# State products ahead of the key pairs, and filling products divided between both places of a level

## The diff under test

On TensorE, the first chunk's state products stand ahead of the key pairs instead of behind them, and on VectorE the state addition stands ahead of the two key evictions. In level 1 the products for U of head half 1 move behind D; in level 2 the output products with U move behind D; in level 3 and 4 one half of mv_tensor and of out_v_tensor moves behind D. No instruction is added or taken away.

```diff
--- before.py
+++ after.py
@@ -1330,10 +1330,11 @@
                 pair_vector(dve, m, 0, 1)
                 level0_vector(dve, m, 1)
                 flip_vector(dve, m, 1, 1)
+            if n >= 0:
+                state_vector(dve, n, 0)
+            if m < 8:
                 pair_vector(dve, m, 1, 0)
                 pair_vector(dve, m, 1, 1)
-            if n >= 0:
-                state_vector(dve, n, 0)
             for lv in range(1, NLV + 1) if m < 8 else ():
                 for hp in (0, 1):
                     y_vector(dve, m, lv, hp)
@@ -1405,24 +1406,23 @@
                              start=True, stop=True)
             i.then_inc(S("D_t"), 1)
 
-        def mv_tensor(pe, m):
+        def mv_tensor(pe, m, hp):
             pe.wait_ge(S("pair_ev"), 4 * m + 4)
             pe.wait_ge(S("tok_ev"), 3 * m + 1)
             pe.wait_ge(S("U_ev"), 4 * m)
             if m == 0:
                 pe.wait_ge(S("smp_r"), 4)
-            for hp in (0, 1):
-                for ht in range(4):
-                    for ck in (0, 1):
-                        mmul(bank[XB[hp]][half(ck), ht * CH:(ht + 1) * CH],
-                             PM[m % 2][half(ck), 1, hp, 0, ht, :], Vt[m % 2][half(ck), head(ht, hp)],
-                             start=ht == 0, stop=False, skip_group_check=True)
-
-        def out_v_tensor(pe, m):
+            for ht in range(4):
+                for ck in (0, 1):
+                    mmul(bank[XB[hp]][half(ck), ht * CH:(ht + 1) * CH],
+                         PM[m % 2][half(ck), 1, hp, 0, ht, :], Vt[m % 2][half(ck), head(ht, hp)],
+                         start=ht == 0, stop=False, skip_group_check=True)
+
+        def out_v_tensor(pe, m, part):
             pe.wait_ge(S("pair_ev"), 4 * m + 4)
             pe.wait_ge(S("tok_ev"), 3 * m + 1)
             pe.wait_ge(S("out_ev"), 2 * m)
-            for ht in range(4):
+            for ht in (2 * part, 2 * part + 1):
                 for ck, hp in quads():
                     mmul(bank[OB[ck]][half(hp), ht * CH:(ht + 1) * CH],
                          Vt[m % 2][half(ck), head(ht, hp)], PM[m % 2][half(ck), 1, hp, 1, ht, :],
@@ -1445,8 +1445,8 @@
                          stc[half(hp), ht, :], AR[n % 2][half(hp), 1, ht, half(ck)],
                          start=False, stop=False, skip_group_check=True)
 
-        def u_tensor(pe, n, ck):
-            for hp in (0, 1):
+        def u_tensor(pe, n, ck, hps=(0, 1)):
+            for hp in hps:
                 pe.wait_ge(S("T_made"), 12 * n + 11 + hp)
                 pe.wait_ge(S("X_ev"), 4 * n + 2 * ck + hp + 1)
                 for ht in range(4):
@@ -1496,12 +1496,12 @@
                 if m < 7:
                     pe.wait_ge(S("th_made"), 4 * (m + 2))
                 token_tensor(m, 0, lambda ht: z[:, ht, blk(m)])
+            if n >= 0:
+                state_tensor(pe, n, 0)
+            if m < 8:
                 pe.wait_ge(S("pair_ev"), 4 * m + 2)
                 pe.wait_ge(S("BK_made"), 2 * m + 2)
                 pair_tensor(m, 1)
-            if n >= 0:
-                state_tensor(pe, n, 0)
-            if m < 8:
                 pe.wait_ge(S("BKd_made"), 2 * m + 2)
                 pe.wait_ge(S("tok_ev"), 3 * m + 1)
                 token_tensor(m, 1, lambda ht: BKd[:, 0, ht, :])
@@ -1516,29 +1516,34 @@
                 pe.wait_ge(S("tok_ev"), 3 * m + 2)
                 y_tensor(pe, m, 1, 1)
             if n >= 0:
-                u_tensor(pe, n, 1)
+                u_tensor(pe, n, 1, (0,))
             if m < 8:
                 pe.wait_ge(S("tok_ev"), 3 * m + 3)
                 d_tensor(pe, m, 1, 0)
                 d_tensor(pe, m, 1, 1)
+                if n >= 0:
+                    u_tensor(pe, n, 1, (1,))
                 y_tensor(pe, m, 2, 0)
                 y_tensor(pe, m, 2, 1)
             if n >= 0:
                 state_tensor(pe, n, 1)
-                out_u_tensor(n, 1)
             if m < 8:
                 d_tensor(pe, m, 2, 0)
                 d_tensor(pe, m, 2, 1)
+                if n >= 0:
+                    out_u_tensor(n, 1)
                 y_tensor(pe, m, 3, 0)
                 y_tensor(pe, m, 3, 1)
-                mv_tensor(pe, m)
+                mv_tensor(pe, m, 0)
                 d_tensor(pe, m, 3, 0)
                 d_tensor(pe, m, 3, 1)
+                mv_tensor(pe, m, 1)
                 y_tensor(pe, m, 4, 0)
                 y_tensor(pe, m, 4, 1)
-                out_v_tensor(pe, m)
+                out_v_tensor(pe, m, 0)
                 d_tensor(pe, m, 4, 0)
                 d_tensor(pe, m, 4, 1)
+                out_v_tensor(pe, m, 1)
                 if 0 <= n < 6:
                     row_tensor(pe, n)
                 pe.wait_ge(S("T_made"), 12 * m + 10)
```

## The program it belongs to

```
def rwkv7_scan(state0, r, w, k, v, kk, a):
...
    def step(S, inp):
        r_t, w_t, k_t, v_t, kk_t, a_t = inp
        sa = jnp.einsum('bhvk,bhk->bhv', S, -kk_t)
        S = (S * w_t[:, :, None, :] + sa[..., None] * (kk_t * a_t)[:, :, None, :]
             + v_t[..., None] * k_t[:, :, None, :])
        return S, jnp.einsum('bhvk,bhk->bhv', S, r_t)
```

## Where the time went without the edit

| | us |
|---|---|
| median of 3 runs | 2658.6 (2655.45 to 2662.87) |
| the profiled execution | 2659.75 |
| its span | 2657.8 |
| TensorE busy in the span | 2531.9 (95%) |
| VectorE busy in the span | 1066.0 (40%) |
| stretch with the recurrence, 1107 to 1345 us | 238.0 |
| one round of its loop, 1191.93 to 1220.30 us | 28.37 |

### One profiled run, no edit

One profiled execution on the slowest core, in us unless ns is written; L12 is line 12 of the kernel. 1 busy time (PEld: TensorE's weight loads), 2 busy tenths in 40 slices (PEclk: granted clock), 3 DMA queues, 4 the chain that ended last, 5 costly groups with the idle time before them and its releaser, 6 DMA issues.

```text
span 2657.8 us, 48629 instructions
## 1 busy us (share of the span) xinstructions
PE 2531.9 (95%) x19691; PEld 2429.8 (91%) x19691; DVE 1066.0 (40%) x1897; ACT 491.9 (19%) x1019; POOL 1090.2 (41%) x863
## 2 busy tenths in 40 slices
PE   5999999999999999888898999789999999999997
PEld 5999999999999998688875999759999999999997
DVE  6332133213362375577664532524433223322323
ACT  4110011001130213333334210222211001100102
POOL 3444444444454453122256441014444444444442
PEclk8999999999999999899998999899999999999999
DMA  3111111111114112000224221331111111111112
GB/s 115 46 45 48 47 45 46 48 48 45 40 51 131 44 31 68 1 4 4 91 96 134 71 76 56 111 123 55 45 44 47 48 48 44 46 48 48 45 38 76
DMA packets 209600, 152.61 MB, mean 57 GB/s; under 512 B 10962, under 2 KB 194869, under 8 KB 208840
## 3 DMA queue, kind: packets, MB, share of 16 engines
q1 hardware_dynamic: 206584, 137.40, 17.1%
q10 hardware_dynamic: 2416, 13.45, 1.4%
q0 software_dynamic: 480, 0.05, 0.0%
HBM read 136.83 MB, written 14.04 MB: 57 GB/s over the span
## 4 chain that ended last, share of the span: by engine, by line
PE 91%; DVE 4%; ACT 2%; issue 2%; POOL 1%; DMA 0%; SPq 0%; DVEq 0%; ACTq 0%
PE bank L453 26%; PE bank L455 25%; PE bank L454 25%; PE bank L2017 1%; PE bank L1402 1%; PE bank L1393 1%; PE bank L1986 1%; PE bank L2052 1%; PE bank L1369 1%; PE bank L416 1%; POOL w_lo L400 0%; DVE y_nat L2211 0%; DVE PM L1276 0%; ACT prob L2075 0%; PE bank L418 0%
## 5 line engine op out<-in xcount | busy, mean ns | idle before, releaser
L354 POOL TENSOR_TENSOR w_hi<-raw,cst 128x512 fp32r<-128x512 f32 x362 | 460.9, 1273 | 1244.3 <-PE bank L455 1067.3
L453 PE MATMUL bank<-h_hi,w_lo 128*128 128x344 f32 x2856 | 919.1, 322 | 7.5 <-issue 7.5
L455 PE MATMUL bank<-h_hi,w_hi 128*128 128x344 f32 x2856 | 912.8, 320 | 0.0
L454 PE MATMUL bank<-h_lo,w_hi 128*128 128x344 f32 x2856 | 912.2, 319 | 0.0
L453 PEld LDWEIGHTS bank<-h_hi,w_lo 128*128 128x128 f32 x2856 | 535.9, 188 | 15.7 <-issue 12.9
L454 PEld LDWEIGHTS bank<-h_lo,w_hi 128*128 128x128 f32 x2856 | 534.9, 187 | 2.8 <-issue 0.5
L455 PEld LDWEIGHTS bank<-h_hi,w_hi 128*128 128x128 f32 x2856 | 536.0, 188 | 1.2
L359 POOL TENSOR_TENSOR w_lo<-raw,w_hi 128x512 fp32r<-128x512 f32 x362 | 479.7, 1325 | 28.4
L455 PE MATMUL bank<-hid_hi,w_hi 128*128 128x344 f32 x1056 | 337.3, 319 | 0.0
L453 PE MATMUL bank<-hid_hi,w_lo 128*128 128x344 f32 x1056 | 337.2, 319 | 0.0
L454 PE MATMUL bank<-hid_lo,w_hi 128*128 128x344 f32 x1056 | 337.1, 319 | 0.0
(11 more groups left out here) (305 smaller groups left out, 2806.5 us busy)
## 6 DMA issues: line engine op xcount, KB each, us to landing
raw<-in_ffn_gate SPq DMA_DIRECT2D x88, 256.0 KB, 2.9
raw<-in_ffn_up SPq DMA_DIRECT2D x88, 256.0 KB, 2.9
raw<-in_ffn_down SPq DMA_DIRECT2D x80, 256.0 KB, 2.8
raw<-in_w_in SPq DMA_DIRECT2D x44, 256.0 KB, 2.8
cache<-in_cache_mem_k SPq DMA_DIRECT2D x8, 1024.0 KB, 5.0
cache<-in_cache_mem_v SPq DMA_DIRECT2D x8, 1024.0 KB, 5.0
x_save<-x ACTq DMA_DIRECT2D x1, 4128.0 KB, 12.5
x<-x_save ACTq DMA_DIRECT2D x8, 516.0 KB, 5.4
```

The source lines that it names most:

```text
L354: nc.gpsimd.tensor_tensor(w_hi[part], raw[part], cst[:, C_ONE:C_ONE + 1, 0:ph["width"]].to_broadcast([P, nk, ph["width"]]), ALU.mult)\
L453: nc.tensor.matmul(out, b, hi, start=first, stop=False)
L454: nc.tensor.matmul(out, a, lo, start=False, stop=False)
L455: m = nc.tensor.matmul(out, a, hi, start=False, stop=last)
```

## Expected

With no work removed, order alone could win TensorE's idle time, at most 3.0 us a block, 21 us in all. The terms gave about -0.25 us a block, -2 us over seven: 2657 us, range 2651 to 2663 us.

## Measured

New time over old: 0.9956, so close to no change.

The changed kernel took 2650.15 us in the median of 6 runs (2645.48 to 2650.92), the kernel before 2662.49 us in the 6 runs beside it (2655.45 to 2664.17). The ratio is 0.9956, with a 95% interval of 0.9943 to 0.997: 0.44% or 11.7 us faster. On another occasion the same kernel stood at 0.9967 (0.9955 to 0.9979), 8.8 us faster by the ratio (the two medians there, 2657.31 and 2650.69 us, are 6.6 us apart). So the gain is real, and its size is known to some 5 us.

A forecast was written before the change was run, and what follows sets the result against it.

The forecast's parts named there:

- state products: Ahead of the key pairs in each block: the hole is moved, not filled, and the first level starts about 0.05 us later.
- level 1: Half the products for U go behind D, so D starts earlier and the 0.39 us wait goes: -0.4 us a block.
- level 2: Output products, 0.55 us, leave the place ahead of D, but VectorE's scan still holds back Ym: -0.2 us a block.
- level 3: ext and th stand ahead of Ym on VectorE, so D waits for VectorE in either order: 0.
- divided filling: Filling products split between both places of a level, in levels 1 to 4: a middle round gains 0.3 us.
- filled hole: Opposite case: the hole ahead of the key pairs, 1.29 us, is filled and that is kept; some 2649 us.
- level 4: Half the output products, 0.32 us, go behind D, where row transposes already fill TensorE up to level 5: +0.3 us a block.

## Looking back

### Why the prediction was wrong

**The main cause of the gain.** The changed kernel is 0.44% faster (0.33% when measured again), and most of the difference between the traces lies in the last round of the recurrence, from its first pairs to the first memory product: 43.4 us before, 36.3 us after, 7.1 of the 10.8 us between the two traces (7.7 of 12.6 us in a second pair of traces). Both traces of the kernel before are of executions slower than its median (2659.75 and 2663.44 us against 2657.67 us over 47 runs), so in the medians this part is likely smaller. In that round ScalarE normalizes the memory tokens ahead of its copy Xs, and TensorE waits 2.9 us for that copy, more than for anything else in the round. Behind this hole TensorE ran at the granted clock of 1.2 GHz for 24.3 us in the kernel before and for 6.5 us in the changed one. With the filling products divided alone the last round took 36.0 us and the kernel was 0.22% faster; with the state products moved alone the round stayed at 43.5 us. With the memory norm moved behind the copy, and all else as before, it took 32.0 us with no low clock at all and the kernel was 0.32% faster; the changed kernel with the same move took 32.7 us there. So the divided filling repaired part of the damage of a hole that only the last round has (7.1 of 11.4 us by these traces). Without that hole the traces show 1.6 us for the order, in the six middle rounds.

**How the 7.1 us divide.** This compares single traces, so it is an estimate. With the old order in the last round and the new one elsewhere, the last round had 13.4 us at low clock and took 39.4 us, 4.0 us less than the same order at 24.3 us. At nearly that amount of low clock (13.3 us) the new order took 37.0 us, 2.4 us less: in the old order both halves of the products for U stand between the hole and the first products D, in the new one only the first half does, and D began 1.22 us behind the restart in the one and 0.38 us in the other of these two traces. Over the whole round TensorE's waits of 0.3 us and more fell from 7.1 to 5.3 us between them, 0.7 us of it in the wait for PM. Another 0.7 us lie between the new order at 13.3 and at 6.5 us of low clock (37.0 and 36.3 us), but at 10.0 us the same order took 35.8 us, so the amount of low clock does not fix the length by itself. The three steps add up to 7.1 us.

**The step that failed.** The prediction took one middle round at full clock, worked out -0.25 us and multiplied by seven, as if all seven took 28.37 us. For six rounds that held: each became 0.26 to 0.29 us shorter, 28.10 instead of 28.37 us in the middle of the loop. The seventh isn't one of them. It has the memory norm in ScalarE's and VectorE's lists, it took 43.4 us, and its granted clock was not 1.00 but 0.72; where the sum had -0.25 us for it, the traces had -7.1 us. The busy row of that round's window shows it. The profile page's row of the granted clock does not: it gives tenths for slices of 66 us, and both slices that the last round touches read 9. The range began at 2651 us, above even the 2649 us that the prediction itself gave for a filled hole.

**The state products.** The prediction said that the hole of 1.3 us ahead of the key pairs would be moved, not filled, since VectorE is busy without a break up to the evictions. The trace shows this: 1.1 us of wait for the same evictions, now ahead of the transposes to Kt. The term was put at +0.05 us and measured +0.20 us (28.57 us a round with this part alone). The start of those four transposes moved by about 0.06 us, as forecast. The rest is in the transposes: before, all eight ran on end in 1.02 us on the chain of waits, 0.51 us for four; behind a wait the last four took 0.66 us. As ends of matmuls are modelled, this division is an estimate; the first Y began 8.43 us behind the round's first pairs before and 8.63 us with this part alone.

**The divided filling.** Put at -0.3 us a round, it measured -0.45 us (27.92 us a round alone). By the starts of Y in the timelines, from level to level: level 1 went from 3.43 to 2.98 us (-0.4 forecast), level 2 from 4.15 to 3.89 us (-0.2 forecast), level 3 from 3.81 to 3.80 us (0 forecast), level 4 from 4.18 to 4.44 us (+0.3 forecast); with the filling divided alone the four levels differ from these by 0.01 us at most. The two terms' errors, +0.15 and -0.15, cancel in the round.

**The forecast time for a filled hole.** The prediction named 2649 us for the case that the hole ahead of the key pairs is really filled. The time came out at 2650 us, but the hole was not filled. That sum agreed by luck: most of the gain between the traces came from the last round.

**The clock.** The rows show two levels only, 1.00 and 0.50, and a clock that stays at 0.50 for many microseconds while TensorE is busy for 0.99 or more of each (1318 to 1331 us in the kernel before). The Trainium skill, in the page "TensorE: Matmul & The Clock Gate", section "A second HAM failure mode: psum-queue depth-cycling", says that small idle times between groups of matmuls can make the clock swing between half and full. The traces here show one hole of 2.9 us and not such frequent small ones: with it gone, the granted clock of the round was 1.00 in the kernel before and 0.95 in the changed one, while the middle round of the kernel before, with a wait of 1.3 us and several shorter ones, stayed at 1.00. The same page's section "What's actually happening" says that the monitor behind the clock does not start with the kernel, so where the clock changes can differ between runs. The traces agree, with 6.5 and 10.0 us of low clock in two executions of the changed kernel's last round.

**What stays open.** Why the divided filling lets the clock come back sooner isn't shown. TensorE was nearly always busy in both orders behind the hole, and something besides the order of that round counts too, as the old order with 13.4 instead of 24.3 us shows; whether it is the moment at which the round begins wasn't tried. How long the last round takes in a usual execution of the kernel before isn't known either, since both traced ones took longer than its median over 47 runs. Another 1.0 to 1.5 us of the gain lies behind the memory products, where short stretches at low clock differ between the kernels; its cause wasn't tried. The two measurements of the gain, 11.7 and 8.8 us, differ by what the kernel before took beside them (2662.49 us in 6 runs and 2657.31 us in 18); the changed one took 2650.15 and 2650.69 us.

### What to carry to other kernels

Before one round of a loop is multiplied by the number of rounds, look at the length and the granted clock of every round: the one with foreign work in it may be worth more than all others. A hole on TensorE costs more than its own length if the clock falls with it: without the 2.9 us of wait the last round of the old order was 7.4 to 11.5 us shorter than in its traces with the wait, and moving the memory norm behind the copies that TensorE waits for gave as much (0.32%) as a new order of TensorE's list (0.33% on the same occasion). Before two traces are subtracted, look where each one's time lies among the runs of its kernel: one execution of the kernel before took up to 11.5 us longer than another. When products are moved into a wait, ask what the engine waited for will be late for next; here the next thing waited for the same evictions.

### What the runs showed of the hardware

Small matmuls of 64 x 64 tiles ran at 1.2 GHz for 13.6 us on end (1317.4 to 1331.0 in the last round of the kernel before) with TensorE busy in every microsecond from 1318 to 1330, so a busy engine alone did not bring the clock back in that time. With the state products moved alone it was 26 us on end (1323 to 1349, busy for 24.7 us). The same groups of work went on at full clock in a middle round with a wait of 1.3 us in it. A group of 32 products D took 1.12 us at full clock and 1.87 us at half.

The mean granted clock of a run went with its time within one kernel, though loosely: the changed kernel took 2645.48 us at 0.983 and 2650.92 us at 0.978. In the 47 runs of the kernel before, the 12 with a mean clock of 0.974 to 0.976 took 2661.13 to 2665.01 us, while the 16 at 0.978 took anything from 2653.47 to 2659.63 us. These spreads are as large as most effects that were measured here. The windows of the traces tell the parts of one execution apart where the times cannot, but only for that execution.
